# Requesting twenty up matrices of the experts from ScalarE's queue instead of SyncE's

## The chip, the core and the metric

The kernel runs on one core of one Trainium2 chip. The metric is the device time of one execution in microseconds (us): the kernel before takes 776.08 us, the median of three runs (774.76 to 776.85). Lower is better.

## What is computed

Two transformer blocks follow each other on one sequence of 256 tokens of width 1024, in float32. The first mixes three branches (pooling, latent attention, attention over a memory) and ends in a mixture of 32 experts; the second is chunked attention and a gated feed-forward layer. What matters here is the mixture of experts. Each token goes to the best of four groups and there to two of eight experts:

```python
expert_idx = g_idx[:, None] * EXPERTS_PER_GROUP + top_i        # two experts a token
...
def run_block(args):
    toks, e = args
    xb = x_pad[toks]
    a = jax.nn.silu(xb @ w_gate_e[e]) * (xb @ w_up_e[e])
    return a @ w_down_e[e]
```

An expert has three matrices: a gate and an up of 1024 x 256 and a down of 256 x 1024, 1 MiB each. All 96 are read from HBM in each execution.

## The kernel before, in words

**Buffers.** The 32 experts are worked through in eight groups of four; "group 2" below is experts 8 to 11. For each group the kernel wants four gates (keys `("eg", n)`), four ups (`("eu", n)`) and four downs (`("ed", n)`). `Weights.plan` (L142) gives each matrix a buffer of 1 MiB out of a ring of 24, so that two groups fit. `wt.slot[u]` is the buffer of matrix `u`, `wt.before[u]` the matrix that was in it before. From group 2 on nearly every matrix takes the buffer of the same kind of matrix two groups earlier (the up of expert 12 that of expert 4, and so on); only two downs of group 6 (experts 24 and 25) and two of group 7 (30 and 31) stand in buffers of group 5. The buffers are slices of the tiles `raw`, `ext` and `big`, and the tiles `gb` and `X`; the trace names them so. The last gate of an odd group and the last gate of an even group lie in `big`, the last down of an even group in `gb`, of an odd group in `X`.

**Requests.** Every transfer is asked for by SyncE, in one written order. `sync` (L494) goes through the units; `fetch(u)` (L495) waits until the matrix before in that buffer has been used up (`released`, L442: a semaphore that TensorE raises as "taken" after the last product with the four matrices of one kind and group), then issues the DMA at L504. `expert(n)` (L567) does it for the experts' matrices, in the order gates, ups, downs of group 0, of group 1, and so on. Group 2's gates come in halves (`fetch_parted`, L506) and so do the last group's ups (`fetch_last_up`, L523, DMA at L530). Behind the experts stand the first matrices of the second block and two rows of gains (L616 to L622).

**TensorE.** `experts(g)` (L1075) waits for four gates and multiplies (L1096), 64 products; in groups 5 and 6 it then runs products that only keep the engine busy (`warm`, L660), waits for four ups and multiplies again. `gather_weights` (L1024, products at L1028) turns the weights, `gather` (L1013) collects the inputs of the next group, `experts_down` (L1108) turns the hidden values (L1105) and multiplies with the downs (L1117), `combine` (L1122, L1127) adds the result up. Group 7 ends differently: its ups are multiplied in two halves with warming products between, and its downs one by one (L1147, L1156).

**ScalarE.** In `scalar` (L1391) the loop over the groups (L1667) waits for the ups to be used up, does the silu (L1672), waits for the turned weights and copies them (CM, L1675), scales half of the next group's gathered inputs (`gather(g + 1)`, L1655 to L1659), copies the hidden values (L1678) and half of the group's result (L1681). TensorE's second half of the gates' products waits for the inputs of L1658. ScalarE issues no DMA.

Of the kernel before, what the change touches and what calls it, by code (L numbers as in the profile page):

```python
# [14 lines left out]
P = 128  # L15
# [48 lines left out]
class Points:  # L64
# [10 lines left out]
    def up(self, name, *key):  # L75
        if name not in self.sems:
            self.sems[name] = self.semaphore("p_" + name.replace(" ", "_"))
        n = self.count[name] = self.count.get(name, 0) + 1
        assert self.real or (name, key) not in self.value, (name, key)
        self.value[name, key] = n  # L80
        self.latest = (self.sems[name], n)
        return self.sems[name], 1

    def at(self, name, *key):
        return (self.sems[name], self.value[name, key]) if self.real else (None, 1)
# [26 lines left out]
class Weights:  # L112
# [29 lines left out]
    def plan(self):  # L142


        freed = [u for u in range(self.dense_end) if self.units[u][2]]
        self.slot, self.before, self.nth = [0] * self.dense_end, [None] * self.dense_end, []
        for n, u in enumerate(freed):
            self.slot[u] = n % DENSE
            self.before[u] = freed[n - DENSE] if n >= DENSE else None
        apart = [u for u in range(self.dense_end) if not self.units[u][2]]  # L150
        for n, u in enumerate(apart):
            self.slot[u] = DENSE + n
        left = [(self.slot[u], u) for u in freed[-DENSE:]]
        uses = [max(q for q in range(self.dense_pieces) if self.place(q) // 2 == z) for z in range(2)]
        self.half_first = uses.index(min(uses))
        self.half_use = min(uses)
        near, far = ([(RAW + z, None) for z in (h, 2 + h)] for h in (self.half_first, 1 - self.half_first))
        ring = ([(RAW - 1, None)] + [(self.slot[u], u) for u in apart] + [(RAW + EXT + z, None) for z in (1, 2, 3)]
                + [(RAW + z, None) for z in (8, 9, 4, 5)] + left[:1] + [(RAW + EXT + BIG, None), (RAW + 7, None)]
                + left[1:3] + [(RAW + EXT, None)] + left[3:4] + near + left[4:] + far + [(RAW + 6, None), (RAW + EXT + BIG + 1, None)])  # L160
        order = [ring[n % len(ring)][0] for n in range(self.expert_end - self.dense_end)]
        held = dict(ring)
        for n, m in ((-16, -4), (-15, -3)):
            order[n], order[m] = order[m], order[n]
        for u, z in zip(range(self.dense_end, self.expert_end), order):
            self.slot.append(z)
            self.before.append(held[z])
            held[z] = u
        left = [u for u in range(self.expert_end - len(ring), self.expert_end) if self.slot[u] < RAW]
        for u in range(self.expert_end, len(self.units)):  # L170
            n = u - self.expert_end
            self.before.append(left[n] if n < RAW else u - RAW)
            self.slot.append(self.slot[self.before[u]])
        times = {}
        self.parted = [u for u in range(self.dense_end, self.expert_end)
                       if self.key.get(self.before[u]) in [("eg", n) for n in range(4)]]
        self.last_up = [self.raws["eu", n] for n in range(28, 32)]
        for u, z in enumerate(self.slot):
            times[z] = times.get(z, 0) + (32 if u in self.parted[2:] else 16)
            self.nth.append(times[z])  # L180
        self.final = {}
        for q, p in enumerate(self.pieces):
            self.final[p.unit] = q
# [104 lines left out]
def program(nc, ctx, x, xT, mem, memT, positions, gate_b, grow, w_route, b_route, rel_ext, cst, out, wt, dense,  # L288
# [4 lines left out]
    def sem(name):  # L293
        return ctx.enter_context(nc.semaphore(name))
# [116 lines left out]
    def slot_view(u):  # L411

        z, (k, n) = wt.slot[u], wt.units[u][1]
        if z < RAW:
            v = raw[:, z, 0:k * n]
        elif z < RAW + EXT:
            v = ext[:, z - RAW, 0:k * n]
        else:
            v = (wide_slots + [t.rearrange("p a n -> p (a n)") for t in (gb, X)])[z - RAW - EXT][:, 0:k * n]
        return v.rearrange("p (k n) -> p k n", k=k)  # L420
# [11 lines left out]
    def rows_out(g, c):  # L432

        home = junk if g > 1 else slot_view(wt.parted[0]).rearrange("p k n -> p (k n)")[:, 1024:2048]
        return home[:, 512 * c:512 * c + 512]

    s_slot = [sem(f"s_slot{z}") for z in range(RAW + EXT + BIG + 2)]
# [4 lines left out]
    def released(u):  # L442

        if wt.units[u][2]:
            return at("wl", wt.final[u])
        key = wt.key[u]
        return at("taken", key[0], key[1] // 4) if key[0] in ("eg", "eu", "ed") else at("taken", key)
# [46 lines left out]
    def sync(e, real):  # L494
# [20 lines left out]
        def fetch_early_half(z):  # L515

            e.wait_ge(*at("logits", 1))
            if z:
                e.wait_ge(*at("squared", "h2", 1, 1))
            first = wt.begin[wt.parted[z]] + 1024 * P  # L520
            e.dma_start(early_halves[z][:, :], dense[first:first + 1024 * P].rearrange("(p m) -> p m", p=P)).then_inc(s_second, 16)
# [45 lines left out]
        def expert(n):  # L567

            if n == 3:
                e.wait_ge(*at("values", "m", 7))  # L570
            if n == 6:
                e.wait_ge(*at("piece", last["br", 2, 1]))
            if n == 8:
                e.wait_ge(*at("piece", last["gate", 1, 1]))
            if n == 11:
                e.wait_ge(*at("merged", 4, 1))
                e.wait_ge(*at("biased", 5, 1))
            if n == 12:
                e.wait_ge(*at("piece", last["br", 1, 1]))
            if n == 15:  # L580
                e.wait_ge(*at("turn", "merged", 4, 1))
            if n == 17:
                e.wait_ge(*at("piece", wt.half_use))
            if n == 20:
                e.wait_ge(*at("piece", last["out", 1]))
            if n == 23:
                for z in range(2):
                    fetch_early_half(z)
                e.wait_ge(*at("h2", 1))
            u = wt.dense_end + n  # L590
            if u == wt.parted[0]:
                fetch_parted()
            elif u == wt.last_up[0]:
                fetch_last_up()
            elif u not in wt.parted + wt.last_up:
                fetch(u)

        bias_at = {first_unit(*key) + k: n for n, (key, k) in enumerate((
# [792 lines left out]
    def scalar(e, real):  # L1391
# [263 lines left out]
        def gather(g):  # L1655
            e.wait_ge(*at("gathered", g, 1))
            for j in range(4):
                t = e.activation(XE[:, 4 + j, :], bank[3][:, P * j:P * j + P], ACT.Copy, scale=G[:, G_EXP + 4 + j:G_EXP + 5 + j])  # L1658
            t.then_inc(*up("XE act", g))  # L1659

        for n in (2, 3):
            e.wait_ge(*(at("gathered", "part", 2) if n == 2 else at("gathered", 0, 1)))
            for j in range(2):
                t = e.activation(XE[:, 2 * n + j, :], bank[n][:, 256 + P * j:256 + P * j + P], ACT.Copy,
                                 scale=G[:, G_EXP + 2 * n + j:G_EXP + 2 * n + j + 1])
            t.then_inc(*up("XE act", "part", n))
        for g in range(8):  # L1667
            if g == 4:
                e.wait_ge(*at("counted"))
                flag_value = e.value_load(flag[0:1, 0:1], min_val=0, max_val=256)  # L1670
            e.wait_ge(*at("taken", "eu", g))
            e.activation(AE, bank[0][:, 0:256], ACT.Silu).then_inc(*up("expert silu", g))  # L1672
            if g < 7:
                e.wait_ge(*at("CM turned", g))
                e.copy(CM, bank[1][:, 0:256]).then_inc(*up("CM", g))  # L1675
                gather(g + 1)
            e.wait_ge(*at("AT turned", g))
            e.copy(AT, bank[1][:, 0:256]).then_inc(*up("AT", g))  # L1678
            if g < 7:
                e.wait_ge(*at("down", g))  # L1680
                e.copy(rows_out(g, 0), bank[2][:, :]).then_inc(*up("YE act", g))  # L1681
            if g == 6:
                for r in range(2):
                    e.wait_ge(*at("CM turned", 7, r))
                    e.copy(ext[:, 8, 512 * r:512 * r + 512], bank[1][:, :]).then_inc(*up("CM", 7, r))
                if real:
                    with e.If(flag_value > limit):
                        general_scalar(e)
# [58 lines left out]
        for step, _ in enumerate(attention("r", 16, 384, causal_exps("r"), r_finish, 6, PT4)):  # L1747
# [5 lines left out]
            if step in TILE_AT:  # L1753
                k = TILE_AT[step]
# [849 lines left out]
```

## Time and profile before

| | |
|---|---|
| median of three runs | 776.08 us |
| the profiled execution | 774.49 us |
| its span, first to last instruction | 772.7 us |
| TensorE busy | 734.9 us (95%) |
| VectorE busy | 418.9 us (54%) |
| ScalarE busy | 338.0 us (44%) |
| moved by DMA | 206.07 MB, 267 GB/s over the span |
| chain that ended last | TensorE 77%, DMA 12%, ScalarE, SyncE's queue and VectorE 3% each |

The profile tells for each instruction when it ran and what its engine waited for. A line such as L1096 is a line of the kernel. "SPq" is SyncE's sequencer, on which a DMA request is an instruction; how long a request takes and how long the transfer needs to land are two different things. The chain of waits is followed back from the last instruction: at each step to what released it. TensorE is busy nearly throughout, but a busy engine may be busy with warming products, so the share of the whole span does not say what bounds the experts' stage.

### The profile page before, as it was taken

To read this page: it belongs to the slowest core of one execution; us is meant where nothing else is said; L and a number is where in the kernel's file an instruction comes from. 1 tells how busy PE (TensorE), PEld (TensorE's weight loads), DVE (VectorE), ACT (ScalarE), POOL (GpSimd) and SP (SyncE) were. 2 spreads that over 40 slices of the span, in tenths; PEclk is the share of its full clock that TensorE was granted. 3 is DMA by queue.
4 is the path that set the end of the run, shared out by engine and by line. 5 is a ranking of instruction groups with operands and counts; after the bars stand their busy time and mean duration, and the time that the engine had idled before them with its cause. 6 is when DMAs were issued, how large, how long until landed. Compare 5 with 4: busy or idle time off the path is not lost.

```text
span 772.7 us, 12515 instructions
## 1 busy us (share of the span) xinstructions
PE 734.9 (95%) x5170; PEld 606.1 (78%) x5170; DVE 418.9 (54%) x738; ACT 338.0 (44%) x604; POOL 32.2 (4%) x64
## 2 busy tenths in 40 slices
PE   8999999999999999999877789999999999999997
PEld 8898888888788866666555559999878888888885
DVE  5667756667667421111010117666668777777675
ACT  5966565554444421111010128465656444344443
POOL 2700000000000000000000001000001000000001
PEclk9999999999999999999999999999999999999999
DMA  8953557347988999999999999953334454545101
GB/s 343 416 212 119 207 219 286 117 170 278 366 313 339 362 391 419 422 420 419 421 421 421 412 419 355 419 174 130 145 109 164 174 208 164 205 176 197 77 1 55
DMA packets 33018, 206.07 MB, mean 267 GB/s; under 512 B 3904, under 2 KB 4288, under 8 KB 11200
## 3 DMA queue, kind: packets, MB, share of 16 engines
q1 hardware_dynamic: 32960, 205.25, 68.2%
q8 instruction: 42, 0.69, 0.4%
q14 instruction: 16, 0.13, 0.0%
HBM read 204.18 MB, written 1.05 MB: 266 GB/s over the span
## 4 chain that ended last, share of the span: by engine, by line
PE 77%; DMA 12%; ACT 3%; SPq 3%; DVE 3%; issue 1%; POOL 0%; DVEq 0%; POOLq 0%; ACTq 0%
PE ps L697 41%; PE ps L767 10%; PE ps L770 5%; PE ps L1096 5%; DMA big<-in_w_gate_e 3%; DMA ext<-in_w_up_e 3%; DMA X<-in_w_down_e 3%; PE ps L1020 2%; PE ps L1117 2%; SPq L504 2%; PE ps L1127 1%; DVE wl L1821 1%; DMA big<-in_rel_ext 1%; ACT wh L1406 1%; SPq L530 1%
## 5 line engine op out<-in xcount | busy, mean ns | idle before, releaser
L1821 DVE TENSOR_TENSOR wl<-raw,wh 128x1024 fp32r<-128x1024 f32 (+3 forms) x181 | 213.2, 1195 | 132.4 <-ACT wh L1406 131.2
L1406 ACT CAST wh<-raw 128x1024 fp32r<-128x1024 f32 (+3 forms) x181 | 181.8, 1024 | 71.5 <-PE ps L697 47.6
L697 PE MATMUL ps<-wh,fra 128*128 128x512 f32 (+3 forms) x636 | 179.2, 367 | 0.5 <-DVE gb L2030 0.5
L697 PEld LDWEIGHTS ps<-wh,fra 128*128 128x128 f32 x636 | 112.9, 189 | 18.2 <-issue 1.0
L697 PE MATMUL ps<-wl,fra 128*128 128x512 f32 (+3 forms) x318 | 115.1, 362 | 0.0
L767 PE MATMUL ps<-fra,wh 128*128 128x512 f32 x352 | 110.7, 396 | 0.7 <-DVE fra L1832 0.7
L770 PEld LDWEIGHTS ps<-fra,wl 128*128 128x128 f32 x352 | 66.1, 188 | 15.5
L697 PE MATMUL ps<-wh,frb 128*128 128x512 f32 x240 | 74.3, 391 | 0.0
L770 PE MATMUL ps<-fra,wl 128*128 128x256 f32 x352 | 69.2, 278 | 0.0
L697 PE MATMUL ps<-fra,wh 128*128 128x256 f32 x368 | 68.0, 286 | 0.1
L697 PEld LDWEIGHTS ps<-wl,fra 128*128 128x128 f32 x318 | 59.9, 188 | 9.0
L697 PEld LDWEIGHTS ps<-fra,wh 128*128 128x128 f32 x368 | 57.3, 191 | 1.3 <-issue 0.7
L2241 DVE TENSOR_TENSOR S<-S,ps 128x256 f32<-128x256 f32 x8 | 3.4, 422 | 100.1 <-ACT S L1672 100.1
L767 PEld LDWEIGHTS ps<-fra,wh 128*128 128x128 f32 x352 | 54.3, 189 | 1.6 <-issue 0.9
L697 PE MATMUL ps<-fra,wl 128*128 128x256 f32 x184 | 52.0, 283 | 0.0
L1096 PE MATMUL ps<-ext,big 128*32 128x256 f32 x320 | 48.3, 408 | 2.7 <-DMA big<-in_w_gate_e 2.5
L697 PEld LDWEIGHTS ps<-wh,frb 128*128 128x128 f32 x240 | 44.1, 188 | 8.5
L1672 ACT ACTIVATE S<-ps 128x256 f32<-128x256 f32 x8 | 3.1, 384 | 107.1 <-PE ps L1096 107.1
L1096 PE MATMUL ps<-raw,big 128*32 128x256 f32 x384 | 43.1, 399 | 6.9 <-DMA raw<-in_w_up_e 3.2
L697 PE MATMUL ps<-wl,frb 128*128 128x512 f32 x120 | 46.7, 390 | 0.0
L1096 PE MATMUL ps<-big 128*32 128x256 f32 x240 | 43.2, 405 | 3.3 <-DMA ext<-in_w_up_e 3.3
L1096 PEld LDWEIGHTS ps<-raw,big 128*32 128x32 f32 x384 | 22.5, 115 | 16.9 <-issue 9.8
(291 smaller groups left out, 1009.7 us busy)
## 6 DMA issues: line engine op xcount, KB each, us to landing
raw<-in_dense SPq DMA_DIRECT2D x79, 1024.0 KB, 5.4
ext<-in_w_down_e SPq DMA_DIRECT2D x20, 1024.0 KB, 18.3
raw<-in_w_gate_e SPq DMA_DIRECT2D x17, 1024.0 KB, 23.4
ext<-in_w_up_e SPq DMA_DIRECT2D x14, 1024.0 KB, 21.1
big<-in_w_up_e SPq DMA_DIRECT2D x8, 1024.0 KB, 18.1
big<-in_w_gate_e SPq DMA_DIRECT2D x7, 1024.0 KB, 27.0
raw<-in_dense SPq DMA_DIRECT2D x13, 512.0 KB, 5.7
raw<-in_w_up_e SPq DMA_DIRECT2D x6, 1024.0 KB, 21.0
```

Source lines behind the costliest of these rows:

```text
L504: e.dma_start(slot_view(u).rearrange("p k n -> p (k n)"), src).then_inc(s_slot[wt.slot[u]], 16)
L530: e.dma_start(slot_view(u).rearrange("p k n -> p (k n)")[:, 1024 * a:1024 * a + 1024], src[:, 1024 * a:1024 * a + 1024]).then_inc(s_slot[w ...
L697: t = e.matmul(o, a, w, start=first and n == 0, stop=final and n == 2, skip_group_check=not check)
L767: e.matmul(bank[b][:, :], h[:, kk, cols[j]], hT_both[:, k], start=(k == 0), stop=(k == 7), skip_group_check=True)
L770: t = e.matmul(bank[b][:, 0:256], l[:, kk, cols[j]], hT[0][:, k], start=False, stop=(k == 7), skip_group_check=True)
L1020: t = e.matmul(bank[2 + a][:, P * (kk % 4):P * (kk % 4) + P], H[:, i, P * kk:P * kk + P], hot[:, P * i:P * i + P], start=(i == 0), stop=(i ...
L1096: t = e.matmul(bank[0][32 * j:32 * j + 32, 256 * half_:256 * half_ + 256], XE[:, kk, 32 * j:32 * j + 32], expert_rows(key, 4 * g + j, kk), ...
L1117: t = e.matmul(bank[2 + c][32 * j:32 * j + 32, :], AT[:, P * k + 32 * j:P * k + 32 * j + 32], slot_view(wt.raws["ed", 4 * g + j])[:, k, 51 ...
L1127: t = e.matmul(turned(k), rows_out(g, k // 4)[:, P * (k % 4):P * (k % 4) + P], CM, start=False, stop=False, skip_group_check=True)
L1406: e.copy(halves(q)[0], piece_view(q)).then_inc(*up("wh", q))
L1821: e.tensor_tensor(l, piece_view(q), h.bitcast(F), ALU.subtract).then_inc(*up("wl", q))
L2241: e.tensor_tensor(AE, AE, bank[0][:, 256:512], ALU.mult).then_inc(*up("expert a", g))
```

## The change

The ups of groups 2 to 6 (experts 8 to 27) go onto a list `by_scalar`. SyncE's `expert` skips them. ScalarE asks for them in `fetch_up`: in groups 0 to 4, after the copy of CM and before it scales the next group's inputs, it waits for the matrix before in each of four buffers and issues four DMAs, for the ups of the group after next. Their buffers, their semaphores and their sources are as before. The ups of groups 0, 1 and 7, all gates and all downs stay with SyncE.

```diff
@@ Weights.plan
         self.last_up = [self.raws["eu", n] for n in range(28, 32)]
+        self.by_scalar = [self.raws["eu", n] for n in range(8, 28)]
@@ sync, expert(n)
-            elif u not in wt.parted + wt.last_up:
+            elif u not in wt.parted + wt.last_up + wt.by_scalar:
                 fetch(u)
@@ scalar
+        def fetch_up(g):
+
+            for n in range(4 * g, 4 * g + 4):
+                u = wt.raws["eu", n]
+                e.wait_ge(*released(wt.before[u]))
+                e.dma_start(slot_view(u).rearrange("p k n -> p (k n)"), w_up_e[0, n].rearrange("(p k) n -> p (k n)", p=P)).then_inc(
+                    s_slot[wt.slot[u]], 16)
+
@@ scalar, the loop over the groups
                 e.wait_ge(*at("CM turned", g))
                 e.copy(CM, bank[1][:, 0:256]).then_inc(*up("CM", g))
+                if g < 5:
+                    fetch_up(g + 2)
                 gather(g + 1)
```

## Rows read from the trace of the kernel before

**Rows 1.** The page: the span, and the transfer rate in 40 equal slices.

```profile
span 772.7 us, 12515 instructions
...
GB/s 343 416 212 119 207 219 286 117 170 278 366 313 339 362 391 419 422 420 419 421 421 421 412 419 355 419 174 130 145 109 164 174 208 164 205 176 197 77 1 55
```

**Rows 2.** The chain of waits, 280 to 520 us: start, duration, what.

```profile
295.29 7.04 PE ps L1096 x128
...
311.61 3.65 PE ps L1127 x16
315.26 7.04 PE ps L1096 x128
...
350.47 26.96 DMA big<-in_w_gate_e
...
377.67 5.38 PE ps L1096 x64
...
391.75 26.95 DMA ext<-in_w_up_e
...
437.25 21.45 DMA X<-in_w_down_e
...
459.81 1.68 PE ps L1156 x24
```

**Rows 3.** SyncE's requests in order of time: start, time to issue, line, transfer.

```profile
282.43 0.80 SPq L504 DMA_DIRECT2D big<-in_w_up_e  x2
...
320.24 3.82 SPq L504 DMA_DIRECT2D big<-in_w_gate_e  x1
...
328.45 4.30 SPq L504 DMA_DIRECT2D ext<-in_w_up_e  x2
...
403.30 0.80 SPq L504 DMA_DIRECT2D ext<-in_w_down_e  x2
```

**Rows 4.** Landing, issue to landed, of the requests at 258.37, 293.01 and 320.24.

```profile
raw<-in_w_up_e SPq DMA_DIRECT2D x1, 1024.0 KB, 5.7
...
gb<-in_w_down_e SPq DMA_DIRECT2D x1, 1024.0 KB, 14.9
...
big<-in_w_gate_e SPq DMA_DIRECT2D x1, 1024.0 KB, 27.4
```

**Rows 5.** TensorE in order of time, groups 5 to 7.

```profile
382.95 2.94 PE L660 MATMUL ps<-C 128*128 128x128 f32 x24
...
393.90 0.44 PE L1028 MATMUL ps<-C,big 128*128 128x128 f32 x2
...
403.18 3.72 PE L1127 MATMUL ps<-big,junk 128*128 128x256 f32 x16
...
424.12 0.44 PE L1028 MATMUL ps<-C,big 128*128 128x128 f32 x2
...
439.68 0.38 PE L1096 MATMUL ps<-ext,big 128*32 128x256 f32 x1 [0.21 <-issue]
...
447.24 1.60 PE L660 MATMUL ps<-C 128*128 128x128 f32 x12
...
452.75 2.09 PE L1147 MATMUL ps<-ext,S 128*32 128x256 f32 x32 [0.46 <-ACT S L1678]
```

**Rows 6.** ScalarE in order of time, group 2: copy of CM, inputs of group 3.

```profile
322.71 0.37 ACT L1675 COPY big<-ps 128x256 f32<-128x256 f32 x1
326.29 1.14 ACT L1658 ACTIVATE big<-ps,C 128x128 f32<-128x128 f32 x4 [3.20 <-PE ps L1020]
```

**Rows 7.** DMA queues from 330 to 360 us: packets, MB, share of 16 engines.

```profile
q1 hardware_dynamic: 1722, 12.54, 100.6%
q8 instruction: 3, 0.05, 0.7%
```

**Rows 8.** Two short stretches: busy time by engine, granted clock, DMA share, GB/s.

```profile
292.00:294.00 2.00, 2.00 (x11) 1.77 (x10) 0.72 (x2) 0.00 (x0) 0.00 (x0) 1.00 1.06 442
...
378.00:380.00 2.00, 2.00 (x28) 1.24 (x23) 0.00 (x0) 0.00 (x0) 0.00 (x0) 0.50 1.02 426
```

## The prediction, made before the changed kernel was run

> **What bounds the kernel now.** I read the page first, to find the stage that the change touches. In the slices of the page [rows 1], 19.3 us each, the reader is to see one plateau: from the sixteenth to the twenty-fourth, 290 to 464 us, the transfers stand at 412 to 422 GB/s. The experts' groups run under it. Next the chain of waits through that stage [rows 2]. Groups follow each other at the pace of computation at first: the gate and up products of group 1 begin at 295.29, those of group 2 at 315.26, 19.97 us apart. From group 5 on the chain is made of transfers: the last gate of group 5 (asked for at 350.47, landed at 377.43), the last up of group 6 (landed at 418.70), the last down of group 7 (landed at 458.70). Behind that last landing only 2.75 us of products stand, to 461.49.
>
> Third, SyncE's requests [rows 3]. While its queue has room a request takes 0.40 us; from 320.24 on one takes 2.15 (4.30 for two), since the queue is full. It goes idle once, for the downs of group 5 to be used up, and asks again at 403.30. Fourth, the landings of single requests [rows 4]: the last down of group 2 lands at 293.01 + 14.9 = 307.9, the last gate of group 4 at 320.24 + 27.4 = 347.6. From 307.9 to 458.7 exactly sixty matrices land, so one costs 150.8 / 60 = 2.51 us (417 GB/s), without a gap. The end of the stage is therefore set by bytes. But not by far: at 19.97 a group computation would reach group 5 at 295.29 + 4 x 19.97 = 375.2, only 2.2 us before its gates land.
>
> **The change, part by part.** Twenty requests and twenty waits leave SyncE; ScalarE gets the same, four behind the copy of CM in each of groups 0 to 4. Bytes, buffers and the semaphores waited on stay. Each wait is on the ups used two groups earlier, and ScalarE has already waited for those before its silu, so the waits themselves cost nothing. SyncE loses time that lies beside the transfers: zero, as its queue holds work anyway.
>
> ScalarE first. Behind the waiting requests stand its half of the next group's inputs (L1658), for which TensorE waits. Between the end of the copy (322.71 + 0.37) and L1658 at 326.29 it sits idle for 3.20 us [rows 6]. Four requests at 0.40 are 1.6 us, hidden there; ScalarE's own price no row shows. The bounds are zero and the full queue's 2.15 each, 8.6 in all, or 5.4 beyond the gap. I take 0.40, because ScalarE's queue gets only four matrices in 20 us, and the request that first met SyncE's queue full, at 320.24, landed 27.4 us later, some eleven matrices on.
>
> The order of landing is the term that matters. Today the ups of a group stand behind all that was asked for before. On a queue of their own they need not: a small second queue, q8 (instructions), moves its three packets between 330 and 360 us while q1 stands at 100.6% with a full backlog [rows 7]. So ups go ahead, and gates and downs fall back by 2.51 us for each up that passes them. How the engines share between two data queues no row shows. The ends are: no up passes, or every one does.
>
> Group 4's gates land at 347.6 now, with the ups of groups 2 and 3 ahead of them. The ups of group 4 are asked for at 323, those of group 5 at 343; with equal turns all eight pass, and the gates land 8 x 2.51 = 20.1 us later, at 367.7. Group 4 could have started at 355.2, so TensorE stands for 12.5 us. It then takes 0.24 to start, 5.38 for the gates (what the 64 products took after a wait at 377.67; half of 7.04, 3.52, without one), 3.52 for the ups, which are there already. The copy of CM is done 0.7 later, at 377.6, and ScalarE asks for the ups of group 6.
>
> Group 5's gates land at 377.4 now; with the ups of its own group ahead, 387.5. When those of group 6 join at 377.6, 9.9 us are left to that landing; 5.7 - 2.5 = 3.2 of them are not spent moving (the request at 258.37 took 5.7 for 2.5 of moving), so 6.7 us or 2.6 matrices are still to move, and with equal turns as many ups come between: 387.5 + 2.6 x 2.51 = **394.1**. The ends are 387.5 (none of them passes) and 397.5 (all four), and 377.4 if the second queue gains nothing at all.
>
> What hangs on this landing is seen on TensorE [rows 5]. From it: 0.24 to start, gates 5.38, warming products to 385.89 (382.95 + 2.94; today they lie in a wait for the ups, the next step coming 8.0 us later and not 3.52; in the new order nothing covers them), ups 3.52; then from 393.90 to 403.18, 9.28 us, until the downs are used. That is 21.3 us after the landing, at 415.4. Only then may SyncE ask for the downs of group 6 (L504). A request with little ahead of it lands 5.7 us later [rows 4], 421.1; everything older, the same set of matrices as now, has landed at 418.7, so the next should land at 418.7 + 2.5 = 421.2. The transfers just do not run dry: 0 us, and above 394.2 one us for one.
>
> Computation is now the later of the two. From the downs' use: 3.65 to the end of group 5 (as 311.61 to 315.26 in group 1), group 6 with gates 3.52, warming 2.94, ups 3.52 (9.9 with a 0.1 overlap, and no wait left that hides the warming), 15.56 from 424.12 to group 7's start at 439.68, then 3.52 + 1.76 + 1.60 + 1.76 for its gates, first ups, warming and second ups, 2.15 from 450.60 to the downs at 452.75, and 8.74 to 461.49. With the first 21.3 that is 69.9 us behind the landing: 394.1 + 69.9 = 464.0, against 461.49: **+2.5 us**. All that follows (the normalization, the bias load, the second block) hangs on this point through the same chain, so it moves as a whole. A landing at 391.6 is break-even: before that the last downs decide, as now.
>
> A landing at 397.5 gives +5.9; one before 391.6 gives 0.
>
> The profiled execution took 774.49, span 772.7 and 1.8 around it, 1.6 below the median of 776.08. Against its own time the forecast is 777.0, against the median **778.6**. A difference under 0.3%, 2.3 us, cannot be told from no change here.
>
> The Trainium skill, page "DMA: Bandwidth & Descriptors", section "Issuing engines are not separate DMA queues", says that requests from several engines run on the same 16 DMA engines and interleave, and that a second issuing engine saves only sequencer time. By that rule alone the sum would be zero, 776.1: SyncE's saved time is hidden; that is the first rival's time. The same page, section "Queues, rings and completion order", says that each DMA engine takes turns between its queues packet by packet; no run here shows that yet, and by it the landing would be the 394.1 taken.
>
> **The rivals.**
>
> First, nothing moves: 776.1. For it: the bytes and the 2.51 us are unchanged, and TensorE has slack until 391.6. It comes so if ups pass fewer gates than equal turns give, or if the requests join SyncE's order. Against: q8's packets pass.
>
> Second, slower by another way: ScalarE's requests take 2.15 us like SyncE's. Each of the five groups then starts 5.4 us later, 27 in all; TensorE reaches group 5 at 402.2, after its gates, and the end is 402.2 + 67.8 (the 69.9 without the start and the 1.86 of the slow products) = 470.0, +8.5: 784.6. It decides from 1.85 us a request. Against: nothing fills ScalarE's queue.
>
> Third, faster: two queues move more than one. The highest short stretch is 442 GB/s at 292 to 294 [rows 8], 6% above 417. Both queues would hold work from 283 to 394.1, 111 us; at 442 that is 104.8, group 5's gates land at 387.8, and the end is 387.8 + 69.9 = 457.7, -3.8: 772.3. It beats zero from 427 GB/s and counts as faster from about 436. Against: that stretch is short, and the DMA share reads 1.06 there and 1.02 at 378 to 380, with nothing idle to fill. (The same row shows the granted clock at 0.50, the 1.2 GHz level, after TensorE's wait; it is the reason for 5.38 instead of 3.52.)
>
> **How the numbers follow.** Equal turns or near it: 0.48, of which 0.30 ends above +2.3 us and 0.18 within. Nothing moves: 0.20. ScalarE's requests dear: 0.17, slower. More bandwidth: 0.15, of which 0.12 counts as faster. So faster 0.12, same 0.41, slower 0.47. Cases of both verdicts hold much of it; the likeliest one's own range is 776.1 to 782.0. The range of 8 in 10 is 774.0 to 785.0: it cuts off most of the full bandwidth case (0.07) and the dearer half of the second rival (0.08).
>
> **What would show it.** Right: ScalarE's four requests take 1.6 us inside its gap; group 4 waits some 12 us for gates, group 5 again, no group from 2 to 6 for ups; gates of group 5 land near 394; the downs of group 6 are asked for near 415; group 7 starts near 445.5 and no wait for its last down is left; DMA stays near 420 GB/s to about 459. Wrong: requests of ScalarE over 1.85 us; gates of group 5 before 391.6; a plateau off 417 GB/s by over 2%; idle DMA between 400 and 420.

## The result, and the profile after

The changed kernel takes **779.51 us** (median of six runs, 778.3 to 782.41) against 775.70 for the kernel before on the same chip (six runs, 774.64 to 777.3). The ratio is 1.0054, 95% interval 1.0039 to 1.0069: slower by 3.0 to 5.4 us, 3.8 by the medians.

The profiled execution of after is the longest of its six, 782.41. Its experts' stage begins late: the silu of group 0 stands at 284.78, against 282.43 in the profile of before. That is 2.35 us which is not charged to the change, for the seven experiments below, all of them variants of the changed kernel, begin theirs at 282.5 to 283.4. Times of after are therefore also given "less 2.35". From that silu to the first normalization behind the experts (L1698, now L1709) before takes 179.1 us and after 184.6; what follows takes 311.2 and 311.3. So all of the loss lies in the stage that the change touches. The 5.5 in this one pair of executions is more than the 3.8 of the medians, since it sets a long run of one kernel beside a short one of the other (774.49 for a median of 776.08).

Line numbers of after are those of before plus 1 up to L1660 and plus 9 to 11 behind it; the four requests of ScalarE are L1667.

**What ends what.** The chain of waits of after, 280 to 490 us (start, duration, what), answers to [rows 2]:

```profile
297.64 7.04 PE ps L1097 x128
...
315.32 36.27 DMA X<-in_w_down_e
...
354.29 42.45 DMA big<-in_w_gate_e
396.74 0.24 issue
396.98 5.77 PE ps L1097 x64
402.76 2.88 PE ps L661 x24
405.63 3.59 PE ps L1097 x64
...
418.49 3.65 PE ps L1128 x16
...
425.74 2.88 PE ps L661 x24
...
447.71 3.61 PE ps L1097 x59
451.32 1.94 issue
453.26 2.36 PE ps L1097 x36
455.62 1.53 PE ps L661 x12
457.15 1.91 PE ps L1097 x32
...
461.01 1.93 PE ps L1148 x32
...
469.33 0.46 ACT fra L1709
```

The reader is to see where the transfers leave the chain. Before, three landings stood in it, the last at 458.70, and 2.75 us of products behind it. Now the last landing in it is that of group 5's gates, 354.29 + 42.45 = 396.74. From there to the end, 72.6 us, it is TensorE's own work, with both stretches of warming products (L661) in it. The last down (asked for by SyncE at 442.10, landed 21.2 us later, at 463.3) is waited for by nobody.

**How late the gates are.** One request of SyncE for the last gate of group 4 and one for that of group 5, from their issue to landing, 1024 KB each, at 322.58 and 354.29; the first answers to the 27.4 in [rows 4]:

```profile
big<-in_w_gate_e SPq DMA_DIRECT2D x1, 1024.0 KB, 47.8
...
big<-in_w_gate_e SPq DMA_DIRECT2D x1, 1024.0 KB, 42.4
```

The same matrix, asked for as early as before (322.58 less 2.35 is 320.23), needs 20.4 us longer: eight matrices of 2.51 are 20.1. TensorE stands for it (its timeline, the wait in brackets):

```profile
370.60 0.65 PE L1097 MATMUL ps<-raw,big 128*32 128x256 f32 x3 [11.36 <-DMA big<-in_w_gate_e]
```

**Who was served.** The DMA queues from 330 to 372 us (packets, MB, share of the 16 engines) answer to [rows 7]; q10, which before has no packet, is ScalarE's:

```profile
q1 hardware_dynamic: 1315, 9.61, 54.9%
q10 hardware_dynamic: 1114, 8.07, 46.2%
```

While both hold work they get nearly equal shares. By the Trainium skill, page "DMA: Bandwidth & Descriptors", section "Queues, rings and completion order", each DMA engine takes turns between its queues packet by packet; the trace agrees, with 54.9% beside 46.2%.

**How much was moved.** Stretches of after (length; busy us of TensorE, its weight load, VectorE, ScalarE, GpSimd; granted clock; DMA share; GB/s):

```profile
314.00:334.00 20.00, 18.55 (x213) 12.23 (x214) 2.65 (x7) 2.70 (x8) 0.00 (x0) 1.00 1.01 419
...
354.00:374.00 20.00, 8.64 (x65) 5.09 (x61) 1.12 (x2) 0.52 (x1) 0.00 (x0) 0.74 1.01 421
...
286.00:288.00 2.00, 2.00 (x20) 2.00 (x20) 0.91 (x3) 0.00 (x0) 0.00 (x0) 1.00 0.97 346
288.00:290.00 2.00, 0.89 (x8) 0.70 (x7) 0.00 (x0) 1.31 (x5) 0.00 (x0) 1.00 0.95 334
416.00:418.00 2.00, 2.00 (x24) 0.63 (x16) 0.00 (x0) 0.59 (x1) 0.00 (x0) 1.00 0.84 348
418.00:420.00 2.00, 2.00 (x15) 1.42 (x8) 1.02 (x2) 0.00 (x0) 0.00 (x0) 1.00 0.54 164
420.00:422.00 2.00, 2.00 (x10) 1.53 (x9) 0.00 (x0) 0.00 (x0) 0.00 (x0) 1.00 0.97 369
```

Two full queues move what one did: 419 and 421 GB/s here (422 and 419 in the stretches of 20 us from 334 and from 374), where [rows 1] have 412 to 422. The last five rows are two dips that before does not have. Against 420 GB/s they lose 4 - 2 x (346 + 334) / 420 = 0.8 us at the start of the stage, and 6 - 2 x (348 + 164 + 369) / 420 = 1.8 us around 418, where SyncE has nothing asked for until the downs of group 5 are used up, at 418.55.

**What the requests cost.** ScalarE in order of time, group 2, answers to [rows 6]; ACTq are its requests:

```profile
325.05 0.37 ACT L1684 COPY big<-ps 128x256 f32<-128x256 f32 x1
325.06 0.82 ACTq L1667 DMA_DIRECT2D big<-in_w_up_e  x2
325.92 0.93 ACTq L1667 DMA_DIRECT2D ext<-in_w_up_e  x2
328.63 1.14 ACT L1659 ACTIVATE big<-ps,C 128x128 f32<-128x128 f32 x4 [3.20 <-PE ps L1021]
```

Four requests take 1.8 us (in group 0 they take 2.7), and the wait that ends at 328.63 is still 3.20, on the same work of TensorE as before: the requests lie inside it. SyncE's queue stays full meanwhile; its request for the last gate of group 5 takes 12.34 us to issue:

```profile
345.14 4.28 SPq L505 DMA_DIRECT2D ext<-in_w_gate_e  x1
354.29 12.34 SPq L505 DMA_DIRECT2D big<-in_w_gate_e  x1
...
418.55 0.81 SPq L505 DMA_DIRECT2D ext<-in_w_down_e  x2
```

The theory after this: the ups go past the gates; group 5's gates land 17 us later; the rest of the stage is then TensorE's serial work, in which the warming products are no longer covered, and this is later than the transfers. **Rival A**: the loss comes with each request on ScalarE, so with their number. **Rival B**: something in the changed program other than the order of landing costs the time, whichever matrices move.

### The profile page after: what moved, and what is told of

Read it like the earlier page. It is cut to its first block, busy times and chain, and to the rows that moved or that the text cites. A ratio compares the mean times of both kernels' runs of the same rounds, so it can differ in the third digit from the quotient of the medians.

```text
span 780.6 us, 12515 instructions
## 1 busy us (share of the span) xinstructions
PE 734.5 (94%) x5170; PEld 605.6 (78%) x5170; DVE 419.1 (54%) x738; ACT 337.7 (43%) x604; POOL 32.6 (4%) x64
## 4 chain that ended last, share of the span: by engine, by line
PE 79%; DMA 12%; ACT 3%; DVE 3%; issue 2%; SPq 0%; POOL 0%; DVEq 0%; POOLq 0%; ACTq 0%
PE ps L698 41%; PE ps L768 10%; DMA big<-in_w_gate_e 5%; PE ps L771 5%; DMA X<-in_w_down_e 5%; PE ps L1097 4%; PE ps L1118 2%; PE ps L1021 2%; PE ps L1128 1%; PE ps L808 1%; DMA big<-in_rel_ext 1%; PE ps L661 1%; DVE wl L1832 1%; ACT wh L1407 1%; DMA raw<-in_dense 1%
## 5 line engine op out<-in xcount | busy, mean ns | idle before, releaser
L1832 DVE TENSOR_TENSOR wl<-raw,wh 128x1024 fp32r<-128x1024 f32 (+3 forms) x181 | 213.3, 1195 | 133.8 <-ACT wh L1407 132.9
L1407 ACT CAST wh<-raw 128x1024 fp32r<-128x1024 f32 (+3 forms) x181 | 181.9, 1024 | 74.7 <-PE ps L698 49.8
L1097 PE MATMUL ps<-ext,big 128*32 128x256 f32 x320 | 45.8, 388 | 4.9 <-DMA big<-in_w_gate_e 4.7
## 6 DMA issues: line engine op xcount, KB each, us to landing
big<-in_w_up_e ACTq DMA_DIRECT2D x6, 1024.0 KB, 10.3
```

The source lines that it names most:

```text
L1097: t = e.matmul(bank[0][32 * j:32 * j + 32, 256 * half_:256 * half_ + 256], XE[:, kk, 32 * j:32 * j + 32], expert_rows(key, 4 * g + j, kk), ...
L1407: e.copy(halves(q)[0], piece_view(q)).then_inc(*up("wh", q))
L1832: e.tensor_tensor(l, piece_view(q), h.bitcast(F), ALU.subtract).then_inc(*up("wl", q))
```

## The experiments

All edits are to the changed kernel. The kernel before, run beside them on the same chip, had medians of 775.84 (first four) and 775.25 (last three).

**Sixteen matrices.** The ups of group 6 go back to SyncE.

```diff
-        self.by_scalar = [self.raws["eu", n] for n in range(8, 28)]
+        self.by_scalar = [self.raws["eu", n] for n in range(8, 24)]
...
-                if g < 5:
+                if g < 4:
```

> Sixteen ups (groups 2 to 5) from ScalarE, the four of group 6 back with SyncE. Theory (order of landing): group 4 still waits some 12 us for its gates, but group 5's gates land about 10 us later than in the kernel before and not 17, near 387.5, before the break-even; the downs of group 6 are asked for in time and the transfers never run dry: no difference to the kernel before, within 1.5 us. Rival A (ScalarE's requests or waits cost time): sixteen of twenty requests, four fifths of the loss, +3 us. Rival B (two queues move less): both queues hold work for some 80 of 111 us, +2.5 to +3 us.

Measured 776.21 (775.39 to 777.83), ratio 1.0010, interval 0.9999 to 1.0021. Its chain of waits, 290 to 480 us:

```profile
320.34 48.52 DMA big<-in_w_gate_e
369.10 9.21 PE ps L1097 x128
...
436.19 18.92 DMA ext<-in_w_down_e
455.15 1.84 PE ps L1148 x16
...
464.24 0.47 ACT fra L1709
```

Group 4's gates are as late as in after (48.5 us to landing), and that costs nothing at the end. Group 5's gates land at 388.7, 106.2 behind this profile's silu of group 0 (282.53) where after has 112.0; TensorE comes to the end of group 7 before its downs, and the transfers are back in the chain. So sixteen of the twenty requests are nearly free, against rivals A and B, by which most of the loss should have stayed.

**The last four alone.** Only the ups of group 6 are ScalarE's.

```diff
-        self.by_scalar = [self.raws["eu", n] for n in range(8, 28)]
+        self.by_scalar = [self.raws["eu", n] for n in range(24, 28)]
...
-                if g < 5:
+                if g == 4:
```

> Only the four ups of group 6 from ScalarE, asked for in group 4 some 20 us earlier than by SyncE now. Theory: they pass group 5's gates, which land some 10 us later (near 387.5); the ups of group 5 stay behind those gates and land some 10 us later too, so TensorE reaches group 6 late: about as slow as the whole change, +3 to +6 us. Rival A: four of twenty requests, +0.8 us. Rival B: both queues hold work for some 20 us, +0.7 us.

Measured 780.01 (779.17 to 780.93), ratio 1.0056, 1.0043 to 1.0069: four requests cost what twenty cost. Its chain of waits:

```profile
351.64 68.28 DMA big<-in_w_gate_e x2
...
445.79 3.61 PE ps L1097 x59
449.41 1.67 issue
```

The four find a second queue that is empty, and all of them pass: group 5's gates are there 105.3 us after the silu of group 0 (283.28), where before has 95.0, 10.3 later for four matrices of 2.51. Then the ups of group 5, which here stand behind these gates on SyncE's queue, are late as well (TensorE waits 1.44 for one at 398.65), and the downs of group 6 are asked for 132.1 after the silu, where after has 133.8. Group 7 starts 162.5 after it, where after has 162.9. The two kernels come to the same place by different waits.

**Requests behind the inputs.** The cover of ScalarE's requests is taken away: they stand behind its half of the next group's inputs, and so ahead of the copy of AT.

```diff
-                if g < 5:
-                    fetch_up(g + 2)
                 gather(g + 1)
+                if g < 5:
+                    fetch_up(g + 2)
```

> All twenty, but ScalarE asks behind the inputs of the next group (L1659 in the changed kernel) instead of before. Theory: the requests move by 4 to 5 us, the order of landing hardly: the same as the changed kernel, +3 to +5 us over the kernel before. Rival A: requests no longer stand before the inputs that TensorE waits for, so the loss goes, within 1 us of the kernel before. Rival B: as the changed kernel.

Measured 784.41 (783.25 to 786.29), ratio 1.0107, 1.0092 to 1.0123. ScalarE in order of time, group 0, and as the last line the copy for which TensorE waits:

```profile
286.78 0.38 ACTq L1667 DMA_DIRECT2D big<-in_w_up_e  x1
...
287.68 1.15 ACTq L1667 DMA_DIRECT2D ext<-in_w_up_e  x2
288.88 0.37 ACT L1689 COPY S<-ps 128x256 f32<-128x256 f32 x1 [0.97 <-issue]
```

This run does not say what it was made for, since the edit moved the requests onto TensorE's path instead of off it: the copy of AT comes 0.97 us late in group 0 and 0.69 in the groups behind it, and the groups follow each other at 22.6, 20.8, 22.5 and 22.8 us instead of 20.0. The requests themselves cost some 0.8 us a group without their cover, as in the second of these four steps, where in after they cost nothing. The rest is not theirs alone. In the first and the third step the granted clock of TensorE, which had stood 2.53 and 2.26 us for the copy, falls to 0.50, the 1.2 GHz level (in the first from 289.3 to 292.7), and its 32 products with the downs take 5.2 and 5.4 us for 3.64; in the second it does not fall, after 2.27. In the fourth TensorE also stands 1.95 us for the gates of group 4.

**No warming ahead of the ups.**

```diff
-                if half_ and g in (5, 6):
+                if half_ and g in ():
```

It leaves out 48 products that only keep TensorE busy and feed no result.

> The changed kernel without the warming products ahead of the ups in groups 5 and 6 (2.9 us each; the results do not depend on them). Theory: nothing hides them any more in the changed kernel, so group 5's downs are used 2.9 us earlier, the transfers do not run dry, and group 7 starts 4 to 6 us earlier: within 1.5 us of the kernel before. Rivals A and B: both leave the loss where it is, +3 to +4 us.

Measured 780.75 (779.19 to 783.5), ratio 1.0070, 1.0052 to 1.0087: no gain at all. The time saved is there in the chain, and goes again:

```profile
441.14 5.86 issue
447.00 7.50 PE ps L1097 x96
```

TensorE comes to group 7 at 441.14, 157.7 us after the silu of group 0 (283.40), 5.2 ahead of after, as two stretches of 2.88 should give. There it stands for 5.86, and its first 96 products take 7.50 instead of 5.97 (3.61 + 2.36), with a granted clock of 0.50 from 447 to 451. The gates that it is about to use had landed at 438.4. So it is no wait for these matrices; as the program is shorter by 48 products of TensorE, the experiment mixes two edits, and the last run below parts them.

**The last four a group later.**

```diff
-                if g < 5:
+                if g < 4:
                     fetch_up(g + 2)
+                elif g == 5:
+                    fetch_up(6)
```

> All twenty from ScalarE, but the four ups of group 6 are asked for one group later, in group 5 instead of group 4. Theory (order of landing): they no longer pass group 5's gates, which land near 105 us after the first silu instead of 112; group 5's downs are used in time, the transfers do not run dry: within 1.5 us of the kernel before, although the number of requests and their place in the group stay. Rivals A (cost of ScalarE's requests) and B (two queues move less): as the changed kernel, +3 to +4 us.

Measured 779.69 (777.67 to 780.7), ratio 1.0051, 1.0037 to 1.0065: as slow as after. The gates of group 5 land 105.0 after the silu (282.88), 7 us earlier than in after; the downs of group 6 are asked for at 126.4 instead of 133.8, and the transfers do not run dry (418 to 422 GB/s from 412 to 422 us). But the loss is back as another wait, in TensorE's timeline:

```profile
416.42 2.94 PE L661 MATMUL ps<-C 128*128 128x128 f32 x24
423.74 0.64 PE L1097 MATMUL ps<-big 128*32 128x256 f32 x2 [4.38 <-DMA ext<-in_w_up_e]
```

The ups of group 6, asked for at 401.73, need 21.88 us, for SyncE's downs of group 6, asked for at 409.30, take turns with them. They land 140.7 after the silu; in before 136.3. Group 7 starts at 162.8, as in after. The total alone would not part this from rivals A and B; the trace does, as the wait has a landing at its end.

**Requests behind the copy of AT.** The same wish as the third run, in a place where the requests hold up nothing of TensorE's.

```diff
-                if g < 5:
-                    fetch_up(g + 2)
                 gather(g + 1)
             e.wait_ge(*at("AT turned", g))
             e.copy(AT, bank[1][:, 0:256]).then_inc(*up("AT", g))
+            if g < 5:
+                fetch_up(g + 2)
```

> All twenty, asked for behind the copy of the hidden values (L1689), where ScalarE idles for 2.23 us: the earlier run with the requests between the inputs and that copy had put them in front of the copy, and each group took about 2.2 us longer. Theory: 1.8 us of requests fit under 2.23, the groups keep 20.0 us, the ups are asked for some 5 us later and pass almost as many gates: as the changed kernel, +2.5 to +4.5 us. Rival A (requests cost where they stand, wherever that is): 2 us a group again, +8 us.

Measured 782.26 (781.03 to 784.42), ratio 1.0099, 1.0084 to 1.0115. That is +7.0 by the medians, beyond the expected +2.5 to +4.5. The first groups are back at 20.0 us each, so no request of ScalarE holds up TensorE. What was lost instead, in stretches of this run:

```profile
285.00:287.00 2.00, 1.75 (x16) 1.56 (x14) 0.45 (x1) 0.45 (x2) 0.00 (x0) 1.00 0.12 47
287.00:289.00 2.00, 0.80 (x8) 0.34 (x12) 0.00 (x0) 0.95 (x4) 0.00 (x0) 1.00 0.58 119
```

At the start of the stage nothing else is queued, so the ups of group 2, asked for 4 to 5 us after the silu, leave the DMA engines idle: 4 - 2 x (47 + 119) / 420 = 3.2 us of bytes. They are not made up: the last gate of group 6 lands 138.5 after the silu (421.12), where after has 135.5, and TensorE waits for it. It is the first dip of after, grown.

**The warming where it is covered.** The two stretches become one, ahead of group 5's gates, where TensorE waits anyway (4.69 us in after); the number of products stays.

```diff
-                if half_ and g in (5, 6):
-                    warm(WARM[6], 3)
+                if not half_ and g == 5:
+                    warm(2 * WARM[6], 3)
```

> The changed kernel with the warming products of groups 5 and 6 (as many as before, so the program keeps its length) moved ahead of group 5's gates, where TensorE waits 5.7 us. Theory: group 5's downs are used 5 us earlier and group 7 starts 5 to 8 us earlier, the transfers decide the end again: within 1.5 us of the kernel before. If the 5.9 us in which TensorE waited for nothing in the run without warming come from the program's shorter length, they do not come back here; if they come from an early arrival at group 7, they do, and the loss stays at +4.

Measured 776.71 (775.39 to 778.26), ratio 1.0015, 1.0006 to 1.0024: +1.5 us instead of +3.8. Its chain of waits:

```profile
377.68 41.23 DMA big<-in_w_gate_e
418.91 0.24 issue
419.15 7.11 PE ps L1097 x128
...
441.78 3.61 PE ps L1097 x59
445.39 1.93 issue
```

Gates and ups of group 6 now run as one piece of 7.11, no L661 between them; group 7 starts 158.7 after the silu, 4.2 ahead of after, and the wait among its gate products has its usual size, 1.93. Two things did not come as expected. The downs of group 6 are asked for 2.1 us earlier than in after and not 5, since TensorE waits 2.64 for the last down of group 5; and the end is still TensorE's own work, not a landing. So the products of L661, which before cost nothing, cost most of what after loses, and the 5.86 of the fourth run does not come from having no warming in those two places, since there is none here either; what is left is the shorter program, and an arrival at group 7 that is 1.0 us earlier.

No version ran faster than the kernel before.

## Why the prediction was right, and which terms missed

The forecast was 778.6, with +2.5 against the median shown; measured were 779.51 and +3.8, inside the range and on the likely side. The mechanism is the predicted one; one step of it failed, one term was mis-sized, and one small loss was not foreseen. In the pair of profiles the sum has +2.5 against 5.5 for the stage, so that the medians come nearer to the forecast than the parts of the sum do; that much of it is luck.

- *ScalarE's requests, 1.6 us, hidden in 3.20*: 1.8, hidden. The second rival is out; the third run shows its price where the cover is gone.
- *Two queues share by equal turns; group 4's gates land at 367.7, TensorE stands 12.5*: 370.4, less 2.35 is 368.0; 11.36.
- *Group 5's gates land at 394.1*: 396.74, less 2.35 is 394.4. This was the least certain step, with ends at 387.5 and 397.5, and it was off by 0.3. Part of that is luck: in the fourth and the seventh run, whose requests are those of after up to this landing, these gates land 110.5 and 110.8 behind the silu of group 0 for the 112.0 of after.
- *Two queues move no more*: 419 to 422 GB/s. The third rival is out. So is the first, "nothing moves". By the Trainium skill, page "DMA: Bandwidth & Descriptors", section "Issuing engines are not separate DMA queues", a second issuing engine saves sequencer time and nothing else. For the rate the trace agrees (421 GB/s before and after); for the time of the kernel the measurement decides, 1.0054, as the order in which matrices land is changed too.
- *21.3 us from that landing to the request for group 6's downs, at 415.4*: 21.8, at 418.55, less 2.35 is 416.2. The gates behind the wait took 5.77 for 5.38.
- *"The transfers just do not run dry: 0 us"*: **this step failed.** They did, by 1.8 us. The sum had a margin of 3.3 us from the request (415.4) to the last landing of the older set (418.7) and came out at 0 with 0.1 to spare. Both ends moved against it: the request came at 418.55, and the last of that set, group 6's last gate, landed at 380.19 + 40.1 = 420.3 (less 2.35: 416.2 and 418.0), which leaves 1.7. By the sum's own rule that makes 1.4 us dry (418.55 + 5.7 against 420.3 + 2.5). The rate falls ahead of that landing, to 348 GB/s from 416 to 418. It does not decide the end, since the last down still landed before TensorE could use it.
- *From group 5's landing to group 7's start*, 50.4 by the terms of the sum: 50.97. (The sum puts that start at 394.1 + 50.4 = 444.5, while the list at the prediction's end says 445.5; measured, less 2.35, is 445.4.)
- *Group 7's start to its downs, 3.52 + 1.76 + 1.60 + 1.76 + 2.15 = 10.79*: **this term was mis-sized.** It measured 461.01 - 447.71 = 13.30. It had been put together from products at their usual pace, with the wait inside group 7 left out. In the trace of before it stands in TensorE's timeline too, with no landing of a matrix at its end:

```profile
444.95 0.41 PE L1096 MATMUL ps<-raw,big 128*32 128x256 f32 x2 [1.65 <-issue]
```

In after it is 1.94 (the chain, at 451.32). It stands among the last gate products of group 7, where the program has no wait at all, and the last of these gates had landed at 442.1. The products on both sides of it, 3.61 + 2.36, are the 64 gates and the first half of the ups and take 5.97 for the 5.28 reckoned. Read off whole, before's own 452.75 - 439.68 = 13.07 would have been right to 0.2.
- *The downs to the end, 8.74*: 8.32.

In sum 72.6 us behind the landing for the 69.9 of the forecast; with the landing's 0.3 the stage ends at 467.0 (less 2.35) for 464.0. The first dip, 0.8 us, was not foreseen: ScalarE asks for the ups of group 2 0.4 to 0.9 us later behind the silu than SyncE did, at the one time when the queue is nearly empty. That this alone makes the dip is not shown: the seventh run asks for the last two of them later still (2.2 and 2.8 us behind the silu, where after has 1.7 and 2.2) and moves 389, 420 and 432 GB/s from 283 to 289 us, so that the dip is not what it still loses. The seventh run has 7.11 us of products, gates and ups, behind the last landing of the older set, where before has 5.38, the ups alone, since in before the gates had landed ahead of them.

What stays open in part is that wait inside group 7: 1.36 to 1.94 us in eight kernels, before among them, and 5.86, at the group's first product, in the one with 48 products fewer. No operand is late and the profile names no releaser. But the queue of instructions, q8, moves a packet of 16 KB in each of them. Here it is in after from 450.8 to 452 us and in the fourth run from 444 to 445.4 (packets, MB, share of the 16 engines):

```profile
q8 instruction: 1, 0.02, 5.2%
...
q8 instruction: 1, 0.02, 4.9%
```

In all nine traces TensorE goes on 1.2 to 1.8 us after the end of this packet: in before it ends at 443.64 and TensorE goes on at 444.95, in after at 451.88 and 453.26, in the fourth run at 445.24 and 447.00. In the fourth run it starts only 3.0 us after TensorE came to group 7 (444.14 against 441.14), in before and after 0.8 and 0.4 us ahead of the wait. So the traces point to a wait for instructions. No run changed when the packet comes, and why it comes so late in the fourth is not shown. That the warming and the late gates make up the loss is shown by the first, second and seventh runs.

## What to carry to other kernels

A second queue does not add bandwidth where one is full; it changes who is served, and what was asked for first can then wait for all of the newcomers (here 20.4 us for eight of them, 10.3 for four), so give it only what is needed next. Before calling filler work or a request free, name the wait that hides it and ask whether the change removes that wait: here both stretches of warming were free until the ups came early. And a wait may be struck from a sum only when the landing that ends it is seen and the change moves that landing; where a stretch stands in the trace whole, read it whole.

## What the runs showed that was not expected

- SyncE's full queue does not hold up ScalarE's: beside a request of SyncE that took 4.28 us (at 345.14) ScalarE's four took 0.37, 0.97 for two and 0.44.
- Four matrices on an empty second queue can cost as much as twenty (1.0056 and 1.0054), since what counts is which landing they push back.
- Taking 48 products out of TensorE's program gave a wait of 5.86 us at the start of group 7 in place of one of 1.9 inside it: 3.9 us more, of the 5.76 (2 x 2.88) that the products had taken, and a lower clock behind it. A packet of the instruction queue ends shortly before TensorE goes on in both.
